# One decoder layer on eight cores: the first conditioning group moves from VectorE to TensorE, and the loads of the second go ahead of a weight unit

## The chip, the cores and the metric

The kernel runs on the 8 cores of one Trainium2 chip, all with the same program and each with its own 64 of the 512 tokens. The metric is the device time of the slowest core, in microseconds (us).

## The reference, cut to what matters

The layer computes, for x (1, 512, 1024) and one vector c (1, 1024):

```python
c_act = jax.nn.silu(c)
cond = (c_act @ w_cond[l] + b_cond[l])[:, None, :]                 # 1024 -> 6 * 1024
shift1, scale1, gate1, shift2, scale2, gate2 = jnp.split(cond, 6, axis=-1)
u1 = x * (1.0 + scale1) + shift1
mix = hybrid_mixer(u1, w_in[l], ..., w_out[l])
x = layer_norm(DEEPNORM_ALPHA * x + (1.0 + gate1) * mix, ln1_g[l], ln1_b[l])
u2 = x * (1.0 + scale2) + shift2
ffn = peer_ffn(u2, w_query[l], sub_keys1[l], sub_keys2[l], expert_u[l], expert_v[l])
x = layer_norm(DEEPNORM_ALPHA * x + (1.0 + gate2) * ffn, ln2_g[l], ln2_b[l])
```

The mixer projects u1 by `w_in`, runs a short gated convolution beside a state-space layer (convolution, SiLU, chunked scan), and projects by `w_out`. The channel mixer `peer_ffn` scores 8 heads against 2 x 128 keys, picks 16 of 16384 experts per head and token, and gathers their rows.

## The kernel before, in words

Everything is float32 and written engine by engine, with semaphores by hand; each engine runs its own list in the order of the code.

**Conditioning.** `w_cond` comes as 48 units of 128x1024 (512 KB), 8 for each of six groups. Groups 0 and 1 (`FIRST`, `SECOND`) are shift 1 and scale 1, each group the columns that one half of the model dimension needs. VectorE adds up a group: `cond_units` (L582 to L594) multiplies each unit by a column of silu(c) and adds it to `csum`, one 128x1024 instruction each, counted by `cond_used`. What is left is a sum over partitions, which TensorE does: `cond_columns` (L978) multiplies eight 128x128 blocks of `csum` by a column of ones and so gets the values as columns in bank 7; `gate_halves` (L987) does the two gate groups as rows. VectorE adds the bias (`half_columns`, L596; `fold_columns` for shift 2 and scale 2, L703) and applies shift and scale to the chunks of x, `xT`, in L620 and L624.

**Weights.** The projections' weights are 38 units of 1 MB (`w_all`), each two pieces. Units 0 to 3 have a place of their own (`early`), the rest a ring of ten (`raw`); units 14 and up wait until their slot has been consumed (semaphore `piece`). SyncE's queue issues them in order (L275 on), behind the first 16 conditioning units, which lie in ring slots that are free so early. POOL's queue brings the other conditioning units into four slots of their own (L353), once VectorE has summed the first 16.

**The order around the change.** SyncE issues: the 8 units of group 0, the first half of x, weight unit 0, 4 units of group 1, weight unit 1, 4 units of group 1, the second half of x, weight units 2, 3 and on. TensorE (L1097 on): columns of group 0, half tiles 0 to 2, columns of group 1, half tiles 3 to 5, then dt rows (L1057), the remaining conv tiles (`xbc_tile`, L1013) in the order 6, 10, 7, 11, 8, 9, with the dt matmuls (L1063) ahead of tile 7. A half tile (`half_tiles`, L994) is 8 matmuls 128x512: half of the contraction of two of the conv tiles 0 to 5. Half tiles 0 to 2 need the first half of x, scaled by group 0, and units 0, 0 and 1; half tiles 3 to 5 need the second half and units 1, 2 and 2. Conv tiles are done when `piece` counts them; ScalarE takes the last tap of each, VectorE the other three (L634).

**Later.** The short convolution, the scan, the gate z and the output projection (`out_unit`, L1242) follow on TensorE; then the norm: VectorE's sums (L833 on), `halves_together` (L1263), ScalarE's rstd (`ln_rstd`, L495), x turned (L1274), scaled by the folded columns of shift 2 and scale 2 (L847, L848), the query projection (L1291). From the first index on, POOL gathers 64 times 1 MB of expert rows (L362), which VectorE and TensorE consume.

## Time and profile before

| | us |
|---|---|
| median of 3 runs | 443.94 |
| the three runs | 443.94, 475.58, 443.29 |
| the profiled execution | 443.54 |
| its span, slowest core (6) | 441.8 |
| spans of the 8 cores | 431.7 to 441.8 |

The span runs from a core's first instruction to its last; the rest of the execution's time lies outside. Rows of the trace are of core 6 where they name no other. Line numbers are those of the kernel before. A float32 matmul stands in the trace as two records, so x48 is 24 matmuls; the last columns of a row tell how long the engine had been idle before it, and what ended that.

### The profile page before, as it was taken

How to read it: one execution, taken by the hardware profiler on the slowest of the kernel's cores; microseconds unless marked ns; L12 is line 12 of the kernel's file. 1: busy time of each engine (PE TensorE's matmuls, PEld its weight loads, DVE VectorE, ACT ScalarE, POOL GpSimd, SP SyncE). 2: the span in 40 equal slices, each digit the busy share in tenths (PEclk: the TensorE clock that was granted, in tenths of full speed). 3: DMA queues.
4: the chain of work that ended last, by engine and by line, in shares of the span. 5: the costliest groups of instructions: out<-in, count | busy, mean ns of one | idle time of the engine just before them, and what ended most of it. 6: DMA issues, size and time to landing. Idle time of an engine off the chain costs nothing.

```text
span 441.8 us, 3476 instructions; the slowest of 8 cores (431.7 to 441.8 us)
## 1 busy us (share of the span) xinstructions
PE 318.2 (72%) x1124; PEld 117.6 (27%) x1124; DVE 256.5 (58%) x590; ACT 70.8 (16%) x165; POOL 96.2 (22%) x124
## 2 busy tenths in 40 slices
PE   0189899999999999987535676544584476956662
PEld 0144443554436334354201022000130011110110
DVE  2655339949615546440847854698844885563653
ACT  1000013633311013211300031000210013100001
POOL 6000210001100000100512314434251332254400
PEclk9999999889899999977855668555596565565656
DMA  6999999997799999999999998999979999899970
GB/s 174 346 327 319 315 333 342 339 343 261 220 296 357 335 299 327 247 335 356 332 336 344 337 349 268 327 339 328 352 245 317 336 347 363 303 287 322 341 309 24
DMA packets 24866, 136.76 MB, mean 310 GB/s; under 512 B 4616, under 2 KB 4744, under 8 KB 11408
## 3 DMA queue, kind: packets, MB, share of 16 engines
q0 software_dynamic: 13824, 83.89, 56.0%
q1 hardware_dynamic: 8928, 52.32, 35.8%
q10 hardware_dynamic: 2096, 0.32, 0.4%
q8 instruction: 9, 0.15, 0.1%
q14 instruction: 9, 0.07, 0.1%
HBM read 136.26 MB, written 0.26 MB: 309 GB/s over the span
## 4 chain that ended last, share of the span: by engine, by line
DMA 39%; PE 33%; DVE 12%; issue 6%; SPq 4%; POOL 2%; ACT 2%; POOLq 0%; DVEq 0%
DMA expert_rows<-in_uv,expert_index 23%; PE banks L1333 7%; PE banks L1023 7%; DMA cond_raw<-in_w_cond 6%; PE banks L1013 6%; DMA weights<-in_w_all 5%; DMA weights<-in_w_cond 5%; SPq L253 4%; PE banks L1291 2%; DVE conv_sums L634 2%; DVE cond_sums L591 2%; POOL expert_rows L362 2%; PE banks L1042 2%; PE banks L1031 2%; PE banks L1343 1%
## 5 line engine op out<-in xcount | busy, mean ns | idle before, releaser
L1333 PE MATMUL banks<-expert_rows,act_of_token 128*64 128x512 f32 x256 | 109.9, 968 | 85.2 <-DVE act_of_token L932 85.1
L945 DVE CUSTOM_DVE_ANT_0 expert_rows<-expert_rows,u_twice 128x1024 f32<-128x1024 f32 x64 | 78.3, 1223 | 59.5 <-DMA expert_rows<-in_uv,expert_index 59.2
L362 POOL DMA_INDIRECT expert_rows<-in_uv,expert_index x64 | 71.4, 1115 | 154.3 <-PE banks L1333 118.1
L1333 PEld LDWEIGHTS banks<-expert_rows,act_of_token 128*64 128x64 f32 x256 | 18.8, 190 | 170.2 <-DVE act_of_token L932 160.1
L253 POOL DMA_DIRECT2D cond_raw<-in_w_cond x32 | 17.3, 541 | 165.1 <-DVE cond_sums L591 128.6
L1003 PE MATMUL banks<-xT,early_weights 128*128 128x512 f32 x96 | 44.0, 620 | 3.0 <-DMA early_weights<-in_w_all 1.6
L591 DVE SCALAR_TENSOR_TENSOR cond_sums<-cond_raw,c_act,cond_sums 128x1024 f32<-128x1024 f32 x28 | 35.8, 1279 | 7.3 <-DMA cond_raw<-in_w_cond 7.1
L548 ACT ACTIVATE act<-h 128x1 f32<-128x1 f32 x64 | 12.6, 201 | 153.0 <-DVE h L945 152.9
L1023 PE MATMUL banks<-weights,u_own 128*66 128x512 f32 x64 | 29.9, 623 | 0.0
L634 DVE SCALAR_TENSOR_TENSOR conv_sums<-banks,ssm_conv_w,conv_sums 128x511 f32<-128x511 f32 (+3 forms) x36 | 23.9, 670 | 8.5 <-ACT conv_sums L391 7.4
L932 DVE TENSOR_SCALAR act_of_token<-own_token,act,gates 128x64 f32<-128x64 f32 x64 | 20.8, 326 | 12.3 <-ACT act L548 10.2
L1003 PEld LDWEIGHTS banks<-xT,early_weights 128*128 128x128 f32 x96 | 19.0, 200 | 26.5 <-issue 23.8
L983 PE MATMUL banks<-ones,cond_sums 128*128 128x1 f32 x64 | 10.3, 291 | 20.5 <-DVE cond_sums L591 20.5
L591 DVE SCALAR_TENSOR_TENSOR cond_sums<-weights,c_act,cond_sums 128x1024 f32<-128x1024 f32 x14 | 18.0, 1284 | 9.7 <-DMA weights<-in_w_cond 9.5
L1291 PE MATMUL banks<-weights,u_T 128*64 128x512 f32 x64 | 20.2, 788 | 2.6 <-DMA weights<-in_w_all 2.6
L1013 PE MATMUL banks<-xT,weights 128*128 128x68 f32 (+1 forms) x64 | 17.8, 434 | 0.0
L1013 PE MATMUL banks<-xT,early_weights 128*128 128x512 f32 x32 | 17.1, 696 | 0.0
L983 PEld LDWEIGHTS banks<-ones,cond_sums 128*128 128x128 f32 x64 | 10.2, 249 | 21.7 <-issue 21.7
L724 DVE TENSOR_TENSOR x_weighted<-banks,state_weight 128x512 f32<-128x512 f32 (+1 forms) x8 | 5.1, 684 | 15.6 <-PE banks L1130 9.1
L1248 PE MATMUL banks<-weights,y_mix 128*64 128x512 f32 x64 | 14.1, 594 | 0.0
L1023 PEld LDWEIGHTS banks<-weights,u_own 128*66 128x66 f32 x64 | 8.9, 144 | 17.7 <-issue 17.6
L1013 PEld LDWEIGHTS banks<-xT,weights 128*128 128x128 f32 x64 | 9.6, 191 | 8.5 <-issue 8.5
(222 smaller groups left out, 274.8 us busy)
## 6 DMA issues: line engine op xcount, KB each, us to landing
weights<-in_w_all SPq DMA_DIRECT2D x34, 1024.0 KB, 20.3
cond_raw<-in_w_cond POOLq DMA_DIRECT2D x32, 512.0 KB, 11.9
weights<-in_w_cond SPq DMA_DIRECT2D x16, 512.0 KB, 15.9
early_weights<-in_w_all SPq DMA_DIRECT2D x4, 1024.0 KB, 24.8
xT<-in_xT SPq DMA_DIRECT2D x2, 1024.0 KB, 19.6
keys<-in_keysT SPq DMA_DIRECT2D x1, 1024.0 KB, 14.4
expert_rows<-in_uv,expert_index POOLq DMA_INDIRECT x64, 11.5
gate_rows<-in_b_cond SPq DMA_DIRECT2D x4, 128.0 KB, 29.5
```

What stands on the lines that cost most here:

```text
L253: eng.dma_start(cond_unit(i), a["w_cond"][i]).then_inc(cond_signal(i)[0], 16)
L362: pool.indirect_dma_start(uv[:, i % SLOTS, :], None, a["uv"], bass.IndirectOffsetOnAxis(ap=eidx[:, j, k:k + 1], axis=0))\
L591: ins = dve.scalar_tensor_tensor(out=o, in0=w, scalar=cact[:, 1, k:k + 1], in1=o, op0=ALU.mult, op1=ALU.add)
L634: ins = dve.scalar_tensor_tensor(out=o[:, lost:], in0=src, scalar=ssw[:, m, k:k + 1], in1=o[:, lost:], op0=ALU.mult, op1=ALU.add)
L932: dve.tensor_scalar(diag[:, i % 2, :], sel[:, :], acol[:, i:i + 1], gates[:, i // TOPK, i % TOPK:i % TOPK + 1], ALU.mult, ALU.mult)\
L945: dve.tensor_tensor_reduce(u, u, xd[:, :], 1.0, 0.0, ALU.mult, ALU.add, hcol[:, i:i + 1])\
L983: ins = pe.matmul(bank[7][:, c:c + 1], csum[:, g % 3, i * P:(i + 1) * P], ones[:, 0:1], start=True, stop=True)
L1003: ins = pe.matmul(bank[first + i][:, :], piece(q)[:, (4 * i + kk) * P:(4 * i + kk + 1) * P], xT[:, k, :], start=(k == 0), stop=(k == KD - 1))
L1013: ins = pe.matmul(bank[m % HALVED][:, 0:ts.stop - ts.start], piece(m)[:, k * P:(k + 1) * P], xT[:, k, ts], start=(k == 0), stop=(k == KD - 1))
L1023: ins = pe.matmul(o[0:rows, :], uo[:, k, SCR - rows:], piece(q0 + i)[:, kk * 512:(kk + 1) * 512], start=(k == 0), stop=(k == KD - 1))
L1291: ins = pe.matmul(bank[1][half(p), :], u2T[:, 4 * u + kk, :], unit(Q0 // 2 + 2 * j + u)[:, kk * 512:(kk + 1) * 512], start=(i + u == 0), s ...
L1333: ins = pe.matmul(bank[2][half(h), :], diag[:, i % 2, :], uv[:, i % SLOTS, D + h * 512:D + (h + 1) * 512], start=(i == 0), stop=(i == TILE ...
```

## The change

1. Group 0 is no longer summed by VectorE. `first_rows` multiplies each unit, as it lands, by the column of silu(c), broadcast to 32 columns: two matmuls 32x512 per unit, into partitions 0 to 31 and 32 to 63 of bank 7. ScalarE copies these rows to `crows` (`rows_out`), and `rows_to_columns` turns them: 4 matmuls by columns of the identity. VectorE's units are counted from 8 on, hence `summed`.
2. SyncE loads weight unit 0 as two pieces with a semaphore each, then all 8 units of group 1, then the second half of x, and then weight unit 1. TensorE does half tiles 0 and 1, the columns of group 1, and then half tiles 2 to 5.
3. Shift 2 and scale 2 are no longer turned by 8 column matmuls each. `norm_rows` sums both over partitions as rows, 4 matmuls 32x512 with 32 columns of ones, between output units 5 and 6; ScalarE copies bank 1, and `rows_to_columns` turns them with 4 matmuls.

```diff
@@ sync
-                load_unit(sp, 0)
-                load_cond(sp, KD, 4)
-                load_unit(sp, 1)
-                load_cond(sp, KD + 4, 4)
+                for h, done in enumerate((first_loaded, e_loaded[0])):
+                    sp.dma_start(piece(h), a["w_all"][0][:, h * D:(h + 1) * D]).then_inc(done, 16)
+                load_cond(sp, KD, KD)
                 load_x(1)
-                for n in range(2, UNITS):
+                for n in range(1, UNITS):
...
-                        sp.wait_ge(s["cond_used"], 2 * (slot_of(n) - HELD_FROM) + 2)
+                        held = 2 * (slot_of(n) - HELD_FROM) + 2
+                        sp.wait_ge(*((s["direct"], held) if held <= KD else (s["cond_used"], summed(held))))
@@ gpsimd
-                pool.wait_ge(s["cond_used"], AHEAD)
+                pool.wait_ge(s["cond_used"], summed(AHEAD))
@@ scalar
-                act.wait_ge(s["cond_used"], KD)
+                def rows_out(signal, rows, o):
+                    act.wait_ge(*signal)
+                    act.activation(crows[0:rows, :], o[0:rows, :], ACT.Copy).then_inc(s["crow_out"], 1)
+                rows_out((s["direct"], KD), 2 * 32, bank[7])
...
+                rows_out((s["crow_mm"], 1), P, bank[1])
                 ln_rstd(0)
@@ vector
                 for h in range(2):
-                    cond_units(KD * h, KD)
+                    if h:
+                        cond_units(KD, KD)
                     half_columns(h)
...
-                    dve.wait_ge(s["cond_mm"], 4)
+                    dve.wait_ge(s["cond_mm"], 3)
@@ tensor
-                def cond_columns(g):
...
+                def first_rows():
+                    pe.wait_ge(s["cact"], 1)
+                    for k in range(KD):
+                        pe.wait_ge(h_loaded[k], 16)
+                        for h in range(2):
+                            ins = pe.matmul(bank[7][32 * h:32 * h + 32, :], cact[:, 1, k:k + 1].to_broadcast([P, 32]),
+                                            cond_unit(k)[:, h * 512:(h + 1) * 512], start=(k == 0), stop=(k == KD - 1))
+                        ins.then_inc(s["direct"], 1)
+                def rows_to_columns(n, rows, columns):
+                    pe.wait_ge(s["crow_out"], n)
+                    for j in range(4):
+                        ins = pe.matmul(columns(bank[7], j), crows[0:rows, j * P:(j + 1) * P], ident[0:rows, 0:rows:32],
                                         start=True, stop=True)
                     ins.then_inc(s["cond_mm"], 1)
+                def norm_rows():
+                    pe.wait_ge(s["cond_used"], summed((SCALE2 + 1) * KD))
+                    for q in range(4):
+                        ins = pe.matmul(bank[1][32 * q:32 * q + 32, :], ones[:, 0:32],
+                                        csum[:, (SHIFT2 + q // 2) % 3, (q % 2) * 512:(q % 2 + 1) * 512],
+                                        start=True, stop=True)
+                    ins.then_inc(s["crow_mm"], 1)
...
-                cond_columns(FIRST)
-                for q in range(HALVED // 2):
-                    half_tiles(q)
+                first_rows()
+                pe.wait_ge(s["consts"], CONSTS)
+                rows_to_columns(1, 2 * 32, lambda o, j: o[:, 0:2 * KD].rearrange("p (a k) -> p a k", a=2)[:, :, j])
+                half_tiles(0)
+                half_tiles(1)
                 pe.wait_ge(s["cond_out"], 1)
-                cond_columns(SECOND)
+                second_columns()
+                half_tiles(2)
                 for q in range(HALVED // 2, HALVED):
                     half_tiles(q)
...
+                    if n == KD - 3:
+                        norm_rows()
...
-                cond_columns(SHIFT2)
+                rows_to_columns(2, P, lambda o, j: o[:, SHIFT2 * KD:GATE2 * KD].rearrange("p (q j) -> p q j", j=4)[:, :, j])
                 halves_together(0)
-                cond_columns(SCALE2)
```

SyncE's queue at the start of the program, before (`weights<-in_w_cond` are conditioning units, `early_weights` weight units 0 to 3):

```order
2 L253 DMA weights<-in_w_cond 128x1024 x8
3 L268 DMA xT<-in_xT 128x2048
4 L234 DMA early_weights<-in_w_all 128x2048
5 L253 DMA weights<-in_w_cond 128x1024 x4
6 L234 DMA early_weights<-in_w_all 128x2048
7 L253 DMA weights<-in_w_cond 128x1024 x4
8 L268 DMA xT<-in_xT 128x2048
9 L234 DMA early_weights<-in_w_all 128x2048 x2
```

and now:

```order
2 L258 DMA weights<-in_w_cond 128x1024 x8
3 L273 DMA xT<-in_xT 128x2048
4 L279 DMA early_weights<-in_w_all 128x1024 x2
5 L258 DMA weights<-in_w_cond 128x1024 x8
6 L273 DMA xT<-in_xT 128x2048
7 L239 DMA early_weights<-in_w_all 128x2048 x3
```

Weight unit 1 has moved behind the second four units of group 1 and the second half of x; unit 0 is two transfers.

TensorE at its start, before (L983 are the columns of a group, L1003 the half tiles, 8 matmuls each) and now (L994 `first_rows`, L1002 the turn, L1011 the columns of group 1, L1043 the half tiles):

```order
-L983 MATMUL banks<-ones,cond_sums 128x1 x8
-L1003 MATMUL banks<-xT,early_weights 128x512 x24
-L983 MATMUL banks<-ones,cond_sums 128x1 x8
-L1003 MATMUL banks<-xT,early_weights 128x512 x24
-L1057 MATMUL banks<-xT,w_dt 16x512 x8
...
+L994 MATMUL banks<-weights,c_act 32x512 x16
+L1002 MATMUL banks<-identity,cond_rows 128x2 x4
+L1043 MATMUL banks<-xT,early_weights 128x512 x16
+L1011 MATMUL banks<-ones,cond_sums 128x1 x8
+L1043 MATMUL banks<-xT,early_weights 128x512 x32
+L1097 MATMUL banks<-xT,w_dt 16x512 x8
```

Half tile 2 stands behind the columns of group 1 instead of ahead of them: 16 and 32 matmuls around the columns instead of 24 and 24.

TensorE at the end of the output projection, before (L1248 output units, L1266 and L1267 the norm's means, L1274 the turn of x) and now (L1291, L1019 `norm_rows`, L1002 their turn, L1311, L1312, L1318):

```order
-L1248 MATMUL banks<-weights,y_mix 64x512 x20
-L983 MATMUL banks<-ones,cond_sums 128x1 x8
-L1266 MATMUL banks<-half_mean_var,mean_of_halves 128x2
-L1267 MATMUL banks<-half_mean_var,half_difference 128x1
-L983 MATMUL banks<-ones,cond_sums 128x1 x8
-L1274 MATMUL banks<-identity,residual 128x128 x4
...
+L1291 MATMUL banks<-weights,y_mix 64x512 x12
+L1019 MATMUL banks<-cond_sums,ones 32x512 x4
+L1291 MATMUL banks<-weights,y_mix 64x512 x8
+L1002 MATMUL banks<-identity,cond_rows 128x4 x4
+L1311 MATMUL banks<-half_mean_var,mean_of_halves 128x2
+L1312 MATMUL banks<-half_mean_var,half_difference 128x1
+L1318 MATMUL banks<-identity,residual 128x128 x4
```

The summing over partitions stands ahead of the last two output units, and no group's columns stand any more between the means and the turn of x.

## Rows read from the trace of the kernel before

**Rows 1.** The page, the span in 40 equal slices of 11.0 us.

```profile
DMA  6999999997799999999999998999979999899970
GB/s 174 346 327 319 315 333 342 339 343 261 220 296 357 335 299 327 247 335 356 332 336 344 337 349 268 327 339 328 352 245 317 336 347 363 303 287 322 341 309 24
```

**Rows 2.** The chain that ended last: start us, us, what.

```profile
112.64 2.64 PE banks L1078 x20
...
177.43 22.44 DMA weights<-in_w_all
```

**Rows 3.** Windows: us, busy PE, PEld, DVE, ACT, POOL, granted clock, DMA share, GB/s.

```profile
86.00:88.00 2.00, 2.00 (x5) 0.97 (x4) 1.97 (x3) 0.60 (x1) 0.00 (x0) 0.50 1.00 338
...
105.00:113.00 8.00, 8.00 (x26) 3.66 (x22) 7.02 (x12) 0.96 (x3) 1.46 (x3) 1.00 0.48 154
```

**Rows 4.** SyncE's queue, timeline and waits (us in total, times, longest).

```profile
36.09 27.72 SPq L234 DMA_DIRECT2D weights<-in_w_all  x9
...
SPq L234 <- PE banks L1013: 48.9, 1, 48.9
```

**Rows 5.** Timeline, PE, core 6: start us, us, what, idle before and releaser.

```profile
25.61 23.15 PE L1003 MATMUL banks<-xT,early_weights 128*128 128x512 f32 x48 [1.59 <-DMA early_weights<-in_w_all]
48.60 1.84 PE L983 MATMUL banks<-ones,cond_sums 128*128 128x1 f32 x16
51.85 20.84 PE L1003 MATMUL banks<-xT,early_weights 128*128 128x512 f32 x48 [1.41 <-DVE xT L624]
72.62 1.91 PE L1057 MATMUL banks<-xT,w_dt 128*16 128x512 f32 x16
...
84.29 1.39 PE L1063 MATMUL banks<-dt_head,dt_rows 128*128 128x16 f32 x8 [0.97 <-ACT dt_rows L413]
85.95 9.97 PE L1013 MATMUL banks<-xT,early_weights 128*128 128x512 f32 x16
```

**Rows 6.** The same of core 1.

```profile
52.13 23.84 PE L1003 MATMUL banks<-xT,early_weights 128*128 128x512 f32 x48 [1.41 <-DVE xT L624]
75.90 1.91 PE L1057 MATMUL banks<-xT,w_dt 128*16 128x512 f32 x16
...
87.62 7.13 PE L1013 MATMUL banks<-xT,early_weights 128*128 128x512 f32 x16
...
104.34 7.13 PE L1013 MATMUL banks<-xT,weights 128*128 128x512 f32 x16
```

**Rows 7.** Cores, from first to last instruction.

```profile
core 1: 440.7 us, clock 0.771
...
core 6: 441.8 us, clock 0.770
```

**Rows 8.** Timeline, VectorE, the sums of groups 0 and 1.

```profile
12.43 7.91 DVE L591 SCALAR_TENSOR_TENSOR cond_sums<-weights,c_act,cond_sums 128x1024 f32<-128x1024 f32 x6 [1.43 <-DMA weights<-in_w_cond]
...
43.38 1.28 DVE L591 SCALAR_TENSOR_TENSOR cond_sums<-weights,c_act,cond_sums 128x1024 f32<-128x1024 f32 x1 [0.32 <-DMA weights<-in_w_cond]
```

**Rows 9.** Timeline, PE, output units and queries.

```profile
181.72 8.80 PE L1248 MATMUL banks<-weights,y_mix 128*64 128x512 f32 x40
...
199.96 5.80 PE L1291 MATMUL banks<-weights,u_T 128*64 128x512 f32 x16 [2.56 <-DMA weights<-in_w_all]
```

**Rows 10.** Timeline, ScalarE, a copy of 128x512 out of a bank.

```profile
161.93 0.60 ACT L478 ACTIVATE x_tokens<-banks 128x512 f32<-128x512 f32 x1 [1.12 <-PE banks L1159]
```

**Rows 11.** DMA issues at 22.99 us (core 6) and 22.48 us (core 1): KB, us to landing.

```profile
xT<-in_xT SPq DMA_DIRECT2D x1, 1024.0 KB, 23.7
...
xT<-in_xT SPq DMA_DIRECT2D x1, 1024.0 KB, 25.7
```

**Rows 12.** POOL's first loads; its DMA queue in 48 to 52 and 56 to 60 us.

```profile
45.32 2.37 POOL L253 DMA_DIRECT2D cond_raw<-in_w_cond  x4 [35.38 <-DVE cond_sums L591]
...
q0 software_dynamic: 49, 0.20, 13.2%
...
q0 software_dynamic: 194, 0.72, 54.5%
```

More of the change, by code:

```diff
@@ L75, with summed @@
 XA_AFTER, KEYS_AFTER = 16, 29
+def summed(i):
+    return i - KD
 def slot_of(n):
@@ L110, in layer @@
         cact = sb("c_act", [P, 2, KD])
[L111 removed]
+        bcond, cond, crows = sb("b_cond", [P, 48]), sb("cond", [P, 48]), sb("cond_rows", [P, 512])
         fold, ln1c = sb("fold", [P, 2, KD]), sb("ln1_columns", [P, 2, KD])
@@ L183, in layer @@
         w_loaded = [sem(f"w_loaded{i}") for i in range(RING)]
-        e_loaded = [sem(f"early_loaded{i}") for i in range(EARLY)]
+        e_loaded, first_loaded = [sem(f"early_loaded{i}") for i in range(EARLY)], sem("first_piece_loaded")
         h_loaded = [sem(f"held_cond_loaded{i}") for i in range(AHEAD)]
@@ L251, in load_cond @@
                 if i >= AHEAD + C_RING:
-                    eng.wait_ge(s["cond_used"], i - C_RING + 1)
+                    eng.wait_ge(s["cond_used"], summed(i - C_RING + 1))
                 eng.dma_start(cond_unit(i), a["w_cond"][i]).then_inc(cond_signal(i)[0], 16)
@@ L301, in _ @@
                         sp.dma_start(keys[:, :, :], a["keysT"]).then_inc(s["keys_in"], 16)
-                sp.wait_ge(s["cond_used"], 6 * KD)
+                sp.wait_ge(s["cond_used"], summed(6 * KD))
                 for r, name in enumerate(("ln1_g", "ln1_b", "ln2_g", "ln2_b")):
@@ L584, in cond_units @@
                         dve.wait_ge(*cond_signal(i))
-                        if k == 0 and g >= 3:
-                            dve.wait_ge(*((s["cond_mm"], 1), (s["cond_mm"], 2), (s["gate_mm"], 2))[g - 3])
+                        if k == 0 and g > SHIFT2:
+                            dve.wait_ge(*((s["cond_mm"], 2) if g == SCALE2 else (s["gate_mm"], 2)))
                         if k == 0:
@@ L593, in cond_units @@
                         ins.then_inc(s["cond_used"], 1)
-                        dve.wait_ge(s["cond_used"], i + 1)
+                        dve.wait_ge(s["cond_used"], summed(i + 1))
                 def half_columns(h):
@@ L975, in _ @@
             def _(pe):
-                pe.wait_ge(s["consts"], CONSTS)
-                def cond_columns(g):
-                    pe.wait_ge(s["cond_used"], KD * (g + 1))
-                    for i in range(KD):
-                        c = (i // 4) * KD + 4 * g + i % 4 if g < GATE1 else KD * g + i
-                        ins = pe.matmul(bank[7][:, c:c + 1], csum[:, g % 3, i * P:(i + 1) * P], ones[:, 0:1],
+                def first_rows():
[6 more added lines that the diff above has]
+                        ins.then_inc(s["direct"], 1)
@@ L984, in cond_columns, with second_columns @@
+                def rows_to_columns(n, rows, columns):
+                    pe.wait_ge(s["crow_out"], n)
+                    for j in range(4):
+                        ins = pe.matmul(columns(bank[7], j), crows[0:rows, j * P:(j + 1) * P], ident[0:rows, 0:rows:32],
                                         start=True, stop=True)
                     ins.then_inc(s["cond_mm"], 1)
+                def second_columns():
+                    pe.wait_ge(s["cond_used"], summed(2 * KD))
+                    for i in range(KD):
+                        c = (i // 4) * KD + 4 + i % 4
+                        ins = pe.matmul(bank[7][:, c:c + 1], csum[:, 1, i * P:(i + 1) * P], ones[:, 0:1],
+                                        start=True, stop=True)
+                    ins.then_inc(s["cond_mm"], 1)
@@ L987, in gate_halves @@
+                def norm_rows():
[3 more added lines that the diff above has]
+                                        csum[:, (SHIFT2 + q // 2) % 3, (q % 2) * 512:(q % 2 + 1) * 512],
+                                        start=True, stop=True)
+                    ins.then_inc(s["crow_mm"], 1)
                 def gate_halves(g, o):
-                    pe.wait_ge(s["cond_used"], KD * (g + 1))
+                    pe.wait_ge(s["cond_used"], summed(KD * (g + 1)))
@@ L994, in half_tiles @@
                 def half_tiles(q):
-                    unit_wait(pe, q // 2)
+                    if q < 2:
+                        pe.wait_ge(e_loaded[0] if q else first_loaded, 16)
+                    else:
+                        unit_wait(pe, q // 2)
                     second, first = q // (HALVED // 2), 2 * (q % (HALVED // 2))
```

3 lines of the change are left out of this document (1 added, 2 removed).

## The prediction, made before the changed kernel ran

> **What bounds the kernel now.** I read the page's slices first: the DMA engines are at 9 or above in nearly every slice, with one hole near 99 to 121 us (the digits 7, 9 and 261, 220 GB/s) [rows 1]. The chain that ended last says what made the hole: up to 112.64 us it runs through TensorE's projections, and from 177.43 us through one weight transfer of 22.4 us [rows 2]. The windows put the hole at 105 to 113 us, DMA share 0.48, with PE busy all 8 us [rows 3]; SyncE's queue issues nothing after 63.8 us (36.09 + 27.72) for the 48.9 us that the list of its waits gives to PE line 1013 [rows 4]. So ring slots come free only when PE has finished the twelfth conv tile, at 112.64 us; from there PE works without a gap to 177 us, and the DMA stream to the end. Whatever moves PE's 112.64 us moves the rest by about as much.
>
> The eight cores confirm it. PE's tile work ends at 112.6 us on core 6 [rows 2] and at 104.34 + 7.0 = 111.3 us on core 1 [rows 6], and these two are the slowest, 441.8 and 440.7 us [rows 7]; core 1's remaining 329.4 us is as long as core 6's 329.2. A core that reached this point later, but at the same time as the others, would end later by the same.
>
> Now PE's early stage, core 6 [rows 5]. It starts the half tiles (each is 4 matmuls on each of 2 tiles, 128x512) at 25.61, when weight unit 0 lands, does 24 matmuls in 23.15 us, the second columns in 1.84, waits 1.4 for VectorE, does 24 more in 20.84 us: 0.868 us each at the fast rate, and 23.15 - 20.84 = 2.3 us lost to a slow start. At 83.3 us it waits 0.97 us for ScalarE's dt rows, and the tile after that takes 9.97 instead of 7.13 us, because the granted clock is 0.50 (1.2 of 2.4 GHz) at 86 to 88 us [rows 3]. Core 1 reached this place 3.3 us later (75.90), waited for nothing, and kept 7.13 [rows 6].
>
> **The change, part by part.**
>
> *First group on PE.* VectorE loses 8 of its sums, from 7.9 to 20.34 us; it was paced by the landings and then by itself (6 in 7.91 us, the last from 19.06) [rows 8]. PE gets 16 matmuls 32x512, two column strips at a time. Matmuls on separate strips overlap: 8 of 16x512, four at a time, take 1.91 us [rows 5], and 20 of 64x512, two at a time, 8.80 us [rows 9], so a pair costs 0.88 us fast and 1.75 slow. Bounds: last row sum at 19.06 + 0.88 = 19.9, or, slow from the third unit on, 12.43 + 6 x 1.75 = 22.9. A ScalarE copy (0.6 for 128x512 [rows 10]), four turning matmuls (eight records, half of the columns' sixteen in 1.84 [rows 5]: 0.9 fast, 1.84 slow) and VectorE's columns and first x chunk (about 1.2) put the first usable chunk at 22.6 to 26.5.
>
> *Unit 0 in two pieces.* The first 512 KB lands 1.6 us before 25.6, at 24.0. So half tiles 0 and 1 (16 x 0.868 + 2.3 = 16.2 us) run from 24.0 to 26.5 and end between 40.2 and 42.7.
>
> *Second group ahead of unit 1.* In the old order the sixteenth conditioning unit lands at 43.3 (VectorE takes it at 43.38 [rows 8]). With 1 MB less ahead of it, at the 315 to 327 GB/s of this stretch [rows 1], that is 3.3 us earlier: 40.0, summed at 41.3. PE does the columns in 1.84 (3.7 at half the clock), ending 43.2 to 46.4 (the latter from 42.7). But weight unit 1 now comes last, behind x's second half: the bytes ahead are the same as ahead of that x half before, which landed at 22.99 + 23.7 = 46.7 [rows 11]. Half tile 2 needs it. I take 47.3, with 0.6 for the POOL loads below. Everything gained until then is hidden under this wait; even the slow bound, 46.4, is.
>
> From 47.3 PE has 32 matmuls to do where it had 24 from 51.85: 27.8 us, plus 2.3 for a slow start, because it idled some 4 us with eight tiny matmuls inside (on core 1, 1.84 us of them and 1.41 idle sufficed: 23.84 instead of 20.84 [rows 6]). End: 77.4, against 72.62 before. Bounds: 75.1 if the clock holds and nothing delays the unit; the upper is with the rivals.
>
> What this buys back on core 6: the 0.97 us wait and the slow tile. VectorE's conv tiles follow at about 64 us and ScalarE's dt rows are out near 84, under PE's xbc tile. Core 1's course without waits [rows 6] is 75.90 to 87.62, 11.7 us; so tile 7 starts at 89.1, against 85.95 (+3.15), and gets 9.97 - 7.13 = 2.84 us back: core 6's 112.64 becomes 112.95. On core 1 there is nothing to buy back: its x half landed at 22.48 + 25.7 = 48.2 [rows 11], so 48.8 + 30.1 = 78.9, against 75.90: +3.0 us. I take these two for the range of the others. The slowest core becomes core 1, 440.7 + 3.0 = 443.7, or core 6, 442.1.
>
> *POOL's loads.* They wait for VectorE's sums, and are issued at about 42.0 instead of 45.32. In the old run its share of the engines is 13.2% in 48 to 52 us and 54.5% only in 56 to 60 [rows 12]. Shifted 3.3 us, that is 13% from about 44.5 to 48, some 0.4 to 0.6 us on unit 1. VectorE gets those units earlier, which costs nothing since its conv tiles then wait for PE.
>
> The Trainium skill's page "DMA: Bandwidth & Descriptors", section "Queues, rings and completion order", says that each DMA engine takes turns, packet by packet, between the queues with work. By that POOL would have half of every engine from its issue; the row of 48 to 52 us, 13%, disagrees for the first four microseconds, that of 56 to 60 us, 54.5%, agrees. The sum by it is the second rival below.
>
> *Norm rows.* Removed: two groups of eight tiny matmuls, 1.84 us each at the fast rate [rows 5]. Added: 4 matmuls 32x512 before the last two output units (0.95, half of the 1.91 row), a ScalarE copy while it has nothing else, 4 tiny ones (0.9). The output sums end about 1.0 later; the turn of x no longer waits for the second group behind it in PE's order, and the fold is done earlier. I take the two as level. PE waits 2.56 us for the query weights there in any case [rows 9], so this costs nothing; without that cover it would be -1.8 (both groups gone from the path, the rows on it: 0.95 + 0.9 - 3.7) to +1.0 us.
>
> **Sum.** +1.9 us on the slowest core's span (441.8 to 443.7). The profiled run took 443.54, that is 1.7 outside the span, and lies 0.4 under the median 443.94. 443.54 + 1.9 = 445.4; with the median's offset 445.8. I say 445.5.
>
> **Rivals.**
> *A. Faster: the clock holds across the wait, and unit 1 is on time.* For: core 6 kept it over 3.2 us of columns and idling [rows 5]. Against: the wait is now twice as long. Core 6 would finish the tiles at 46.7 + 27.8 + 11.7 + 23.85 (112.64 - 85.95 - 2.84) = 110.1, 2.6 us earlier, core 1 level: slowest span 440.7, time 442.4.
> *B. Slower: POOL's loads take half of the engines from their issue at 42.* The 4.7 us left to 46.7 become 9.4, unit 1 lands at 51.4, 4.1 later than I take. For: the share of 54.5% later on. It decides from a share of about a quarter up (4.7 x 1/3 = 1.6 us). Time 445.5 + 4.1 = 449.6.
> *C. The clock falls again at tile 7.* The 68-column tile and the tiny dt matmuls stand before it as ever; against: core 1, without a wait, kept it [rows 6]. 2.8 more: 448.3.
> *D. The change does not reach the end.* Bytes are the same and the DMA engines near full; a few microseconds late at 113 are given back by transfers that then meet less. For: slices of 350 GB/s and more stand beside slices of 300 later on [rows 1]. Against: cores 1 and 6 took equally long from there. Time 443.9.
>
> **Chances.** Forecast 0.50 (its own range 444 to 447.5), A 0.17, B 0.10, C 0.10, D 0.13. The range 441.0 to 450.0 holds all five with the spread between runs (443.29 and 443.94) and leaves the tails out. About 2% is what a measurement of this kernel tells from no change; 2% is 8.9 us, beyond every case: faster 0.02, slower 0.04, same 0.94.
>
> **What would show it.** Right: PE idle before half tile 2, ended by the DMA of unit 1, at 45 to 49 us on every core; the dt matmuls at 75 to 79; no wait for dt rows and a tile 7 of 7.1 us on cores 4, 6 and 7; the twelfth tile done at 112 to 115 on all cores; the first gather no earlier than before. Wrong: PE's second run of half tiles beginning before 45; a DMA hole that ends before 110; a wait of PE that names VectorE or ScalarE there; the gap before the query matmuls ended by VectorE.

## The result, and the profile after

The changed kernel takes 446.05 us (median of 42 runs, 443.88 to 453.57), the kernel before 443.99 us (42 runs, 440.72 to 475.58). The ratio is 1.0054, with a 95% interval of 1.0036 to 1.0072: 2.1 us slower by the medians and 2.4 by the ratio, within the 2% that a measurement tells from no change, but not zero. In some executions of every kernel here, whatever it does, one die shows a lower granted clock and the time is longer; ratios, intervals and mean times leave them out, the medians hold all. The profiled execution took 445.63 us, its slowest core 443.9 [of before: rows 7].

The spans of the changed kernel, from first to last instruction:

```profile
core 0: 435.9 us, clock 0.772
core 1: 443.5 us, clock 0.766
...
core 3: 443.9 us, clock 0.760
...
core 6: 433.7 us, clock 0.781
```

Core 1 went from 440.7 to 443.5, but core 6, the slowest before, ends 8 us earlier and core 3 is the slowest, with core 1 close by. Which core is the slowest changes from execution to execution: over all that were measured, each of the eight is it at least once. The chain that ended last, of the changed kernel (core 3; start us, us, what):

```profile
22.36 24.79 DMA early_weights<-in_w_all
47.19 29.16 PE banks L1043 x64
76.35 1.84 PE banks L1097 x16
```

These three answer to what stood behind [rows 2]: the end now hangs on one transfer, weight unit 1, until 47.19 us, and then on PE alone. Its timeline says the same (PE, core 3, changed kernel; the last columns are the idle time before and its releaser):

```profile
20.57 1.02 PE L1002 MATMUL banks<-identity,cond_rows 64*128 64x2 f32 x8 [0.78 <-ACT cond_rows L380]
23.51 17.02 PE L1043 MATMUL banks<-xT,early_weights 128*128 128x512 f32 x32 [1.91 <-DMA early_weights<-in_w_all]
...
41.48 1.92 PE L1011 MATMUL banks<-ones,cond_sums 128*128 128x1 f32 x16 [0.96 <-DVE cond_sums L602]
47.19 29.16 PE L1043 MATMUL banks<-xT,early_weights 128*128 128x512 f32 x64 [3.79 <-DMA early_weights<-in_w_all]
76.28 1.91 PE L1097 MATMUL banks<-xT,w_dt 128*16 128x512 f32 x16
...
104.72 7.13 PE L1053 MATMUL banks<-xT,weights 128*128 128x512 f32 x16
```

Beside [rows 5]: half tiles from 23.5 instead of 25.6, the second columns done at 43.4 instead of 50.4, and then 3.79 us of idling, ended by the DMA of unit 1. By the dt rows, at 76.28 instead of 72.62, the whole early gain is gone. Before, there was a wait for ScalarE at 83.3 us and a slow tile of 9.97; now PE works from 47.19 on without a gap. The windows (us; busy PE, PEld, DVE, ACT, POOL; granted clock; DMA share; GB/s) and POOL's DMA queue in 44 to 48 us:

```profile
44.00:48.00 4.00, 0.81 (x1) 0.50 (x2) 2.55 (x8) 0.64 (x1) 0.57 (x1) 0.50 0.79 276
48.00:50.00 2.00, 2.00 (x4) 0.76 (x3) 0.00 (x0) 0.00 (x0) 0.00 (x0) 0.50 0.92 354
86.00:88.00 2.00, 2.00 (x22) 1.95 (x21) 1.85 (x3) 0.90 (x2) 0.00 (x0) 1.00 1.00 330
105.00:113.00 8.00, 8.00 (x27) 4.12 (x26) 6.65 (x9) 1.45 (x3) 1.58 (x3) 1.00 0.62 215
```

```profile
q0 software_dynamic: 14, 0.06, 3.9%
```

The granted clock is at its lower level, 1.2 GHz, when unit 1 lands, and it is full at 86 to 88, where [rows 3] had 0.50. The DMA hole before 113 us is there as before, less deep (share 0.62 instead of 0.48). POOL's queue, whose loads are issued at 41.99 instead of 45.32 [rows 12], took 3.9% of the engines' time in these four microseconds around unit 1's landing on core 3; on the eight cores it is 2.2 to 18.8%, 8% on average.

### The profile page after: what moved, and what is told of

Its sections match the earlier page's. It is cut to its first block, busy times and chain, and to the rows that moved or that the text cites. A ratio compares the mean times of both kernels' runs of the same rounds, so it can differ in the third digit from the quotient of the medians.

```text
span 443.9 us, 3480 instructions; the slowest of 8 cores (433.7 to 443.9 us)
## 1 busy us (share of the span) xinstructions
PE 322.0 (73%) x1132; PEld 112.7 (25%) x1132; DVE 247.1 (56%) x582; ACT 71.8 (16%) x167; POOL 95.9 (22%) x124
## 4 chain that ended last, share of the span: by engine, by line
PE 39%; DMA 37%; DVE 9%; issue 5%; SPq 5%; POOL 2%; ACT 1%; POOLq 0%; DVEq 0%
DMA expert_rows<-in_uv,expert_index 24%; PE banks L1053 7%; PE banks L1063 7%; PE banks L1043 7%; PE banks L1377 6%; DMA early_weights<-in_w_all 6%; DMA weights<-in_w_all 5%; SPq L258 4%; PE banks L1335 2%; POOL expert_rows L367 2%; DMA cond_raw<-in_w_cond 2%; PE banks L1082 2%; PE banks L1071 2%; PE banks L1387 1%; DVE expert_rows L957 1%
## 5 line engine op out<-in xcount | busy, mean ns | idle before, releaser
L957 DVE CUSTOM_DVE_ANT_0 expert_rows<-expert_rows,u_twice 128x1024 f32<-128x1024 f32 x64 | 78.3, 1224 | 59.5 <-DMA expert_rows<-in_uv,expert_index 59.0
L1043 PE MATMUL banks<-xT,early_weights 128*128 128x512 f32 x96 | 46.2, 645 | 5.7 <-DMA early_weights<-in_w_all 5.7
L602 DVE SCALAR_TENSOR_TENSOR cond_sums<-cond_raw,c_act,cond_sums 128x1024 f32<-128x1024 f32 x28 | 35.8, 1279 | 8.5 <-DMA cond_raw<-in_w_cond 8.4
L1043 PEld LDWEIGHTS banks<-xT,early_weights 128*128 128x128 f32 x96 | 19.8, 208 | 30.6 <-issue 24.2
L994 PE MATMUL banks<-weights,c_act 128*32 128x512 f32 x32 | 10.1, 756 | 9.7 <-DMA weights<-in_w_cond 9.7
L1291 PE MATMUL banks<-weights,y_mix 128*64 128x512 f32 x64 | 14.3, 595 | 0.0
L401 ACT ACTIVATE conv_sums<-banks,ssm_conv_w 128x512 f32<-128x512 f32 (+1 forms) x12 | 7.4, 623 | 33.7 <-PE banks L1043 17.8
```

What stands on the lines that cost most here:

```text
L602: ins = dve.scalar_tensor_tensor(out=o, in0=w, scalar=cact[:, 1, k:k + 1], in1=o, op0=ALU.mult, op1=ALU.add)
L957: dve.tensor_tensor_reduce(u, u, xd[:, :], 1.0, 0.0, ALU.mult, ALU.add, hcol[:, i:i + 1])\
L1043: ins = pe.matmul(bank[first + i][:, :], piece(q)[:, (4 * i + kk) * P:(4 * i + kk + 1) * P], xT[:, k, :], start=(k == 0), stop=(k == KD - 1))
L1291: ins = pe.matmul(bank[4][half(h), :], ymix[:, 2 * n + p, :], unit(OUT0 // 2 + n)[:, p * D + h * GW:p * D + (h + 1) * GW], start=(n + p == ...
```

## One rule for the twelfth tile

With all 14 traces that exist at the end (before, changed and twelve experiments, 8 cores each), the end of PE's twelfth conv tile can be read from two other times: when PE starts the dt rows (`banks<-xT,w_dt`), and when VectorE starts its first conv sums (`conv_sums<-banks`). On 77 of the 112 cores the first VectorE row stands at least 6.1 us ahead of the dt rows, and the twelfth tile ends 35.4 to 35.8 us after the dt rows began. On 33 cores that lead was under 5.7 us, and all 33 took longer, up to 47.2 us; seen from VectorE's row it is 41.8 to 45.6 us on them, and on no core is it less than 41.8. The two cores left, with leads of 5.8 and 5.9 us, took 37.6 and 36.0.

The rows say where the two chains meet: at the dt matmuls (`banks<-dt_head`), which need the dt rows that ScalarE copies out behind VectorE's conv sums. VectorE and then ScalarE, core 6 of the kernel before:

```profile
66.03 1.28 DVE L591 SCALAR_TENSOR_TENSOR cond_sums<-cond_raw,c_act,cond_sums 128x1024 f32<-128x1024 f32 x1 [0.88 <-DMA cond_raw<-in_w_cond]
67.36 4.54 DVE L634 SCALAR_TENSOR_TENSOR conv_sums<-banks,ssm_conv_w,conv_sums 128x511 f32<-128x511 f32 x6
```

```profile
81.24 0.72 ACT L397 ACTIVATE xb_channels<-conv_sums,ssm_conv_b 128x512 f32<-128x512 f32 x1 [2.04 <-DVE conv_sums L634]
81.87 2.37 ACT L413 ACTIVATE dt_rows<-banks 16x512 f32<-16x512 f32 x4
```

The dt rows are out at 84.24, which is 16.9 us after VectorE's first conv sums, as on 86 of the 112 cores (never less). PE, where nothing holds it, is at the dt matmuls 10.5 us after it began the dt rows, and needs 24.9 us from there to the end of the twelfth tile at the full clock, up to 28.4 where its idling had cost it the clock. So the chains are level at a lead of 16.9 - 10.5 = 6.4 us, and 16.9 + 24.9 is the 41.8. On every core with a lead under 6 us PE has a wait there that names VectorE's `conv_sums` or ScalarE's `dt_rows`; the wait of 0.97 us in [rows 5] is one of them. And what VectorE's first conv sums had waited for is in its row before them: on all 112 cores the sum of group 2 just ahead of them had waited for its DMA, and only in e8 did the conv sums then wait once more, for the tap of their own tile. So the place has two bounds: PE with its early weights, and VectorE with the units of group 2 that POOL's queue brings. The rule was read out of all these traces together, after the last run; no expectation below states it as a whole (e9's first rival names the second bound), and no run was made to test it.

The means over the cores of one profiled execution each (us), with the ratio of the times to those of the kernel before on the same chip. "Lead short" counts the cores with more than 35.8 us from the dt rows to the end of the tile.

| kernel | half tiles with unit 1 | dt rows | first conv sums | 12th tile ends | lead short | ratio and 95% interval |
|---|---|---|---|---|---|---|
| before | | 73.5 | 66.9 | 111.0 | 4 | 1 |
| changed | 46.8 | 76.3 | 66.0 | 111.7 | 0 | 1.0054 (1.0036 to 1.0072) |
| e1 | 45.4 | 74.8 | 68.1 | 111.2 | 2 | 1.0009 (0.9968 to 1.0051) |
| e2 | 49.6 | 79.4 | 68.8 | 114.9 | 0 | 1.0060 (1.0013 to 1.0106) |
| e3 | | 75.0 | 68.3 | 111.8 | 3 | 1.0001 (0.9959 to 1.0043) |
| e4 | | 73.5 | 70.2 | 114.0 | 7 | 1.0054 (1.0017 to 1.0091) |
| e5 | 51.2 | 78.8 | 68.9 | 114.2 | 0 | 1.0025 (0.9986 to 1.0063) |
| e6 | 45.3 | 75.2 | 67.7 | 111.2 | 1 | 0.9979 (0.9935 to 1.0023) |
| e7 | 48.6 | 78.4 | 72.6 | 116.1 | 4 | 1.0124 (1.0069 to 1.0180) |
| e8 | 53.5 | 83.7 | 70.9 | 119.1 | 0 | 1.0132 (1.0059 to 1.0205) |
| e9 | | 73.0 | 69.9 | 114.2 | 8 | 1.0039 (1.0008 to 1.0071) |
| e10 | | 73.7 | 69.4 | 113.3 | 5 | 1.0042 (1.0012 to 1.0072) |
| e11 | 48.6 | 78.3 | 68.2 | 113.7 | 0 | 1.0032 (1.0010 to 1.0053) |
| e12 | 49.3 | 79.0 | 69.1 | 114.5 | 1 | 1.0012 (0.9984 to 1.0040) |

e1 to e4 were measured on one chip, e5 to e8 on a second, e9 to e12 on a third, before and changed together in an earlier measurement whose chip is not on record. One trace is a sample: e11 is the changed kernel again, and its tile ends 2 us later than in the first trace; e4 has the instructions of before up to there, and its tile ends 3 us later. Only differences larger than that, or ones with a row that names the wait, are leaned on.

## The experiments

**e1: unit 1 ahead of x's second half.** Only the order of SyncE's loads in the changed kernel:

```diff
                 load_cond(sp, KD, KD)
+                load_unit(sp, 1)
                 load_x(1)
-                for n in range(1, UNITS):
+                for n in range(2, UNITS):
```

> The changed kernel with one swap on SyncE: weight unit 1 ahead of the second half of x. Theory (unit 1's landing holds half tile 2 and everything behind it): unit 1 lands 3.3 us earlier, at 42 to 45; half tile 2 starts right behind the columns of group 1, at 43 to 45, the idle time there falls from 3 to 4 us to under 1, and the slow start of 2.3 us mostly goes; dt matmuls at 71 to 74 instead of 75 to 78; on cores that then wait for the dt rows 1 us comes back as a wait, on some the slow tile 7. Time 2 to 4 us under the changed kernel, 442 to 444. Rival D (the early stage does not reach the end): stage markers move, the time does not, 446. Rival (the second half of x becomes the late one): half tile 3 waits for VectorE, nothing gained.

448.18 us, ratio 1.0009. PE, core 4 of e1:

```profile
44.44 1.92 PE L1012 MATMUL banks<-ones,cond_sums 128*128 128x1 f32 x16 [2.56 <-DVE cond_sums L603]
46.65 29.43 PE L1044 MATMUL banks<-xT,early_weights 128*128 128x512 f32 x64 [0.29 <-DMA early_weights<-in_w_all]
76.01 1.91 PE L1098 MATMUL banks<-xT,w_dt 128*16 128x512 f32 x16
```

The wait for the unit is 0.29 instead of 3.79 us; what is left ahead of the half tiles is the columns of group 1. The dt rows start 4.7 us earlier than in e2, which was measured beside it with the wait in place, and the twelfth tile ends 3.6 us earlier. The mean time is 447.5 us against 449.8 in e2, 2.3 us less (95% interval 1.0 to 3.6). e2 also has the norm groups as columns, which no run here showed to cost anything. The slow start stayed on six cores (29.4 to 30.8 us, 29.43 in the row); on the two where PE had only 2.2 and 2.7 us between its two runs of half tiles, they took 27.7 us. As one of the forecasts of this run had it, on two cores the wait for the dt rows came back.

**e6: the same, and the norm groups as columns again.** The edit is that of e1 with that of e2 (next).

> Part 1, unit 1 ahead of the second half of x, and the norm as columns: both suspected costs gone. Theory: half tile 2 at 43 to 46, output sums 1.0 us earlier than with the rows, time 2 to 4 us under the changed kernel and 0 to 2 under the kernel before. Rival (the early stage's gain is taken back by slow clocks and by the dt wait, as the first such run suggests): level with the kernel before.

448.06 us, ratio 0.9979 (0.9935 to 1.0023), on another chip than e1, with the same stage times within 0.4 us. It is the fastest of all by its ratio, and level with the kernel before within its interval. Beside e5, on the same chip, its mean time is 2.0 us less (0.6 to 3.4). Against the kernel before, both the theory (0 to 2 us faster) and the rival (level) lie within the interval.

**e8: unit 1 behind unit 2 as well.** The wait is made longer by one more unit ahead of it:

```diff
                 load_x(1)
+                load_unit(sp, 2)
+                load_unit(sp, 1)
-                for n in range(1, UNITS):
+                for n in range(3, UNITS):
```

> The changed kernel with the suspected wait doubled: weight unit 2 ahead of unit 1. Theory: unit 1 lands 3.3 us later, at 49 to 51, half tiles, dt rows and the twelfth tile each 3.3 us later, and the time by 2.5 to 3.3: 448.5 to 449.5 on a chip where the changed kernel takes 446. Rival D (given back later): markers move, the time by less than 1.

455.61 us, ratio 1.0132 (1.0059 to 1.0205; six runs only, so it is slower, but by how much is uncertain). PE, core 1 of e8:

```profile
44.06 1.92 PE L1013 MATMUL banks<-ones,cond_sums 128*128 128x1 f32 x16 [1.89 <-DVE cond_sums L604]
56.18 30.22 PE L1045 MATMUL banks<-xT,early_weights 128*128 128x512 f32 x64 [10.20 <-DMA early_weights<-in_w_all]
86.33 1.91 PE L1099 MATMUL banks<-xT,w_dt 128*16 128x512 f32 x16
```

The half tiles that need the unit began at 53.5 us on average. On the same chip unit 1 landed at 48.8 in e5 and 48.6 in e7: it came about 5 us later, where 1 MB at the rates of [rows 1] takes 3.3. POOL's loads have a larger share of the engines by then; that this is the difference was not tried apart. The later dt rows pass unchanged to the twelfth tile (83.7 + 35.4 = 119.1), and to the end: between e5 and e8, on one chip, the tile ends 4.9 us later and the mean time is 4.8 us longer (interval 2.2 to 7.5; that the two numbers agree so well is luck). So a delay at this place is not absorbed by the stream behind it. The cores of single traces say the same: among the eight of one kernel, a core whose tile ends 1 us later starts its first gather 1.1 us later on average, and ends 1.4 us later (correlation 0.92 and 0.75 over the 112 cores).

**e7: POOL's loads held until unit 1 has landed.**

```diff
                 pool.wait_ge(s["cond_used"], summed(AHEAD))
+                pool.wait_ge(e_loaded[1], 16)
```

> The changed kernel, POOL's first conditioning loads held until weight unit 1 has landed. Theory (POOL's loads cost unit 1 0.4 to 0.6 us): unit 1 lands 0 to 0.6 us earlier, group 2's sums 4 to 5 us later, the conv tiles may wait for them; time level with the changed kernel within 1. Rival B (POOL takes half of the engines from its issue): unit 1 lands 3 to 4 us earlier.

453.69 us, ratio 1.0124. Unit 1 landed at 48.6 us on average of the cores; in e5, on the same chip and with POOL's loads going ahead, at 48.8. From the landing of x's second half to that of unit 1 it took 3.6 us in e7 and 3.5 in e5. So those loads did not delay it by anything that can be seen. What the hold did is in VectorE's and PE's rows of core 2 of e7:

```profile
63.47 0.75 DVE L601 TENSOR_SCALAR cond_sums<-cond_raw,c_act 128x1024 f32<-128x1024 f32 x1 [12.82 <-DMA cond_raw<-in_w_cond]
...
76.21 2.31 DVE L647 SCALAR_TENSOR_TENSOR conv_sums<-banks,ssm_conv_w,conv_sums 128x511 f32<-128x511 f32 x3
```

```profile
79.19 1.91 PE L1098 MATMUL banks<-xT,w_dt 128*16 128x512 f32 x16
...
90.21 3.07 PE L1054 MATMUL banks<-xT,weights 128*128 128x68 f32 x16 [2.04 <-DVE conv_sums L647]
```

VectorE idles 12.82 us for the first unit of group 2, does four sums ahead of its first conv sums (76.21, a lead of 3.0 us), and PE has to wait for it. Four cores have a short lead, and the latest tile of the eight ends at 121.8 us instead of 116.5 in e5. The expectation had said that the conv tiles may wait, and had put the time level within 1 us; it came out 4.5 us above e5. This was the first sign of the second bound.

**e5: the wait filled with four matmuls.** They use data that is there and write a bank that is overwritten later:

```diff
                 second_columns()
+                for k in range(4):
+                    pe.matmul(bank[6][:, :], piece(0)[:, k * P:(k + 1) * P], xT[:, k % 4, :], start=True, stop=True)
                 half_tiles(2)
```

> The changed kernel with four 128x512 matmuls more, into an unused bank, between the columns of group 1 and half tile 2; their result is overwritten, they only fill the wait for unit 1 (3.5 us at the fast rate in a wait of 3 to 4). Theory (2.3 us of the loss is the slow start behind the wait, the rest the landing): half tile 2 starts when unit 1 lands, as in the changed kernel, and half tiles 2 to 5 take 27.7 us instead of 29.2 to 30.6; time 1.5 to 2 us under the changed kernel. Rival (the landing alone counts): 27.7 us as well but no change in time. If the fill is late, half tile 2 starts up to 1 us later and the gain is that much less.

449.80 us, ratio 1.0025. PE, cores 1 and 4 of e5:

```profile
43.52 3.09 PE L1011 MATMUL banks<-ones,cond_sums 128*128 128x1 f32 x16 [1.60 <-DVE cond_sums L602]
46.47 5.85 PE L1146 MATMUL banks<-xT,early_weights 128*128 128x512 f32 x8
52.16 27.63 PE L1043 MATMUL banks<-xT,early_weights 128*128 128x512 f32 x64
...
42.73 1.92 PE L1011 MATMUL banks<-ones,cond_sums 128*128 128x1 f32 x16 [1.61 <-DVE cond_sums L602]
44.51 3.68 PE L1146 MATMUL banks<-xT,early_weights 128*128 128x512 f32 x8
48.02 27.63 PE L1043 MATMUL banks<-xT,early_weights 128*128 128x512 f32 x64
```

With the fill, the 32 half-tile matmuls take 27.63 us on every core; without it they took 29.2 to 30.6 in the changed kernel, 29.6 on average, and 29.8 in e7 on the chip of e5. That measures the slow start: 1.9 to 2.2 us. But on core 1 the fill itself ran mostly at the lower clock (5.85 us instead of 3.68; granted clock 0.60 in 46.5 to 52.0 us, against 1.00 on core 4 in 44.5 to 48.0), as on seven of the eight cores (5.4 to 6.4 us), and it pushed the half tiles back: unit 1 lands at 48.8 us on average, they begin at 51.2. The dt rows come no earlier (78.8 on average, 78.4 in e7 on the same chip), so nothing is won.

**e3: group 0 on PE alone.** Of the change only its first part: the loads in the order of before, unit 0 whole, norm groups as columns.

```diff
-                cond_columns(FIRST)
+                first_rows()
+                pe.wait_ge(s["consts"], CONSTS)
+                rows_to_columns(1, 2 * 32, lambda o, j: o[:, 0:2 * KD].rearrange("p (a k) -> p a k", a=2)[:, :, j])
                 for q in range(HALVED // 2):
                     half_tiles(q)
```

> The kernel before with part 1 alone: group 0 on TensorE, unit 0 whole, loads and half tiles in the old order, norm as columns. Theory: x's first chunk is ready 2 us earlier, but the half tiles still start when unit 0 lands at 25.6, so the time is that of the kernel before, 444.0 within 0.5. Rival (the work on TensorE itself costs, by a bank or by the clock): above 445. Rival (VectorE's sums did hold the start): up to 1 us faster, 443.

447.62 us, ratio 1.0001 (0.9959 to 1.0043): this part costs and brings nothing that can be measured, that is, less than some 2 us.

**e2: the changed kernel with the norm groups as columns; e4: the kernel before with the norm groups as rows.** e2, cut to its core (e4 is the reverse, put into the kernel before):

```diff
-                    if n == KD - 3:
-                        norm_rows()
...
-                rows_to_columns(2, P, lambda o, j: o[:, SHIFT2 * KD:GATE2 * KD].rearrange("p (q j) -> p q j", j=4)[:, :, j])
+                norm_columns(SHIFT2)
                 halves_together(0)
+                norm_columns(SCALE2)
```

> The changed kernel with part 3 undone: shift 2 and scale 2 again by eight column matmuls each. Theory of the prediction (part 3 is level, hidden under the query weights): time within 0.3 us of the changed kernel. Rival (the rows' 1.0 us before the last output units is on the path, since the query weights' cover is only 1 to 2 us and gone on two cores): output sums 1.0 us earlier, first index up to 0.9 us earlier, time 0.5 to 1 us under the changed kernel.

> The kernel before with part 3 alone. Prediction's theory: level, 444.0. Rival (1.0 us on the path of the output sums, 0.2 to 0.7 given back behind the norm): first index 0 to 0.7 us later, 444.5.

e2: 449.84 us, 1.0060. e4: 450.22 us, 1.0054. They contradict each other: taking the rows out brings nothing, putting them in costs half a per cent, and e4's interval (1.0017 to 1.0091) leaves out level. Its trace shows a loss elsewhere, but it is one execution, of 452.08 us, and so not the proof that the others lost it there too. Up to the output units it issues the same instructions as the kernel before, and yet seven cores have a short lead; on core 7 the first conv sums began at 75.8 us. POOL issued the units of group 2 at 45.5 to 48.9 us there, against 42.8 to 46.4 in the trace of before. PE, core 7 of e4:

```profile
74.17 1.91 PE L1076 MATMUL banks<-xT,w_dt 128*16 128x512 f32 x16
78.26 8.80 PE L1032 MATMUL banks<-xT,early_weights 128*128 128x512 f32 x16 [2.18 <-DVE conv_sums L636]
89.80 3.65 PE L1032 MATMUL banks<-xT,weights 128*128 128x68 f32 x16 [2.73 <-DVE conv_sums L636]
```

**e9 to e12: the early parts on the old order, and part 3 twice more.** e9 is the changed kernel with the loads and the half tiles in the order of before and the norm groups as columns; group 0 on PE and unit 0 in two pieces stay.

```diff
-                load_cond(sp, KD, KD)
+                load_cond(sp, KD, 4)
+                load_unit(sp, 1)
+                load_cond(sp, KD + 4, 4)
...
-                half_tiles(0)
-                half_tiles(1)
+                for q in range(HALVED // 2):
+                    half_tiles(q)
```

> The changed kernel with the order of loads of before (unit 1 ahead of group 2's units) and the norm groups as columns again; group 0 on PE alone and weight unit 0 in two pieces stay. Theory (the loss is the wait for weight unit 1, and the gains at the start are real where nothing waits behind them): the half tiles start at about 24 us instead of 25.6 (first piece of unit 0 lands sooner), tile 2's second half waits little or not at all for unit 1, the dt rows start up to 1.6 us earlier than in the kernel before (about 72 to 73), the 12th tile ends 0 to 1.6 us earlier: 0 to 1.6 us faster than before, ratio 0.996 to 1.000. Rival (the conversion is bound by the condition sums and the state tiles, not by when the half tiles end): half tiles early, then the same wait before tile 7, 12th tile and time level with before, 1.000. Second rival: as slow as the changed kernel, 1.005, then group 0 on PE or the pieces cost it.

450.83 us, ratio 1.0039. By the expectation e9 should have been as fast as before or faster. By the number its second rival, 1.005, is nearest, but the traces do not put the loss on the early parts themselves; they show the mechanism of its first rival, the condition sums as the bound. PE and then VectorE, core 1 of e9:

```profile
72.33 1.91 PE L1098 MATMUL banks<-xT,w_dt 128*16 128x512 f32 x16
...
85.13 3.65 PE L1054 MATMUL banks<-xT,weights 128*128 128x68 f32 x16 [3.83 <-DVE conv_sums L647]
```

```profile
61.03 0.75 DVE L601 TENSOR_SCALAR cond_sums<-cond_raw,c_act 128x1024 f32<-128x1024 f32 x1 [7.59 <-DMA cond_raw<-in_w_cond]
...
69.81 1.28 DVE L603 SCALAR_TENSOR_TENSOR cond_sums<-cond_raw,c_act,cond_sums 128x1024 f32<-128x1024 f32 x1 [1.28 <-DMA cond_raw<-in_w_cond]
71.14 4.54 DVE L647 SCALAR_TENSOR_TENSOR conv_sums<-banks,ssm_conv_w,conv_sums 128x511 f32<-128x511 f32 x6
```

PE needs no unit 1 here, starts the dt rows at 72.33, and gives it all back: VectorE had to wait for POOL's units of group 2, its conv sums begin 1.2 us before the dt rows, and PE idles 3.83 us. All eight cores have a short lead. Beside e11, on the same chip, the dt rows are 5.2 us earlier and the twelfth tile ends 0.5 us later: POOL issued the units of group 2 at 47.0 us on average instead of 43.5, and the first conv sums began at 69.9 instead of 68.2. So the wait for unit 1 costs its length only up to where the other bound lies.

e10 is e9 with the norm rows:

> As the run with unit 0 in pieces, the old order of loads and norm columns, but with the norm groups as row streams, as the change has them: it prices that part alone on the good order. Theory (the rows cost 1.0 us ahead of the residual turn, which the wait for the query weights takes back): level with its twin, within 0.3 us. Rival (the rows reach the end, as the run with them alone had it): 0.5 to 2 us above its twin, a ratio higher by 0.002 to 0.005.

450.10 us, ratio 1.0042 beside 1.0039. e11 is the changed kernel again, e12 the edit of e2 again beside it:

> The changed kernel itself, once more, as the yardstick on the chip of this job. Its first measurement gave a ratio of 1.0054 (1.0036 to 1.0072); theory: 1.003 to 1.008 here. If it comes out at 1.000, single ratios of the other runs are to be read with that uncertainty.

450.46 us, ratio 1.0032: the first result holds.

> The changed kernel with the norm groups as columns again, measured beside the changed kernel on one chip. Theory (the row streams cost nothing at the end): within 0.3 us of it, a ratio within 0.001. Rival (the row streams cost what they showed alone): 1 to 2 us below it, a ratio lower by 0.002 to 0.005.

450.57 us, ratio 1.0012 beside 1.0032, the intervals overlap. The three pairs on one chip differ, with rows minus without, by +0.0054, +0.0003 and +0.0020, 1.2 us on average; by mean times the last two are -0.4 and +0.3 us. Only e4 leaves out level, and it stays unexplained. The traces say level. From the end of the twelfth tile to the end of the output sums it takes 78.4 us on average in the eight kernels with norm rows and 77.1 in the six without, so the rows cost 1.3 us there; to the first gather it is 100.3 and 100.4, so they are given back by then.

## Why the prediction came out as it did

**Right: the wait and what ends it.** Half tile 2 was put behind the DMA of unit 1 on every core, at 45 to 49 us (47.3 on core 6, 48.8 on core 1); it began at 45.5 to 48.0, 46.8 on average, and PE's idle time there names that DMA. Slow start: 2.3 predicted, 1.9 to 2.2 by e5. The dt rows were put at 75 to 79; they began at 74.9 to 77.7, 76.3 on average. e1 and e8 moved this one transfer in both directions, and the dt rows followed.

**Right: what is bought back.** The dt wait and the slow tile are gone; tile 7 takes 7.1 us on all cores. The prediction took the wait to be PE's arriving early and did not ask what ScalarE had waited for; the rows above show that it was VectorE.

**Off in size: the twelfth tile.** The prediction took +0.3 us (core 6) and +3.0 (core 1) and expected it done at 112 to 115 on all cores. It ended at 110.3 to 113.2: four cores were earlier than that. The terms are these: the dt rows came 2.8 us later on average, and 2.0 us were bought back, since four cores of before had a short lead, (1.7 + 4.9 + 4.5 + 4.9) / 8; the prediction names three of them among its signs, but prices core 6 alone. That leaves +0.8 on average. Core 1, for which +3.0 was forecast, moved by +1.4 (111.3 to 112.7): unit 1 came to it at 48.0 and not 48.8, and its slow start was 1.7. Core 6, for which +0.3 was forecast, moved by -2.1 (112.5 to 110.3), as its dt rows began at 74.9 and not at 77.4.

**Lucky: the number.** The slowest core's span moved by 2.1 us, near the forecast's 1.9, but not by the forecast's terms. The latest tile of the eight cores moved by +0.3 (112.9 to 113.2) and the latest first gather not at all (214.0), so in this pair of traces the slowest core's loss stands behind the first gather. The prediction added the same rest, 329 us, to both of its cores and said that the eight cores confirm it; over the eight cores of before the rest is 321.9 to 329.4 us, and core 6, forecast at 442.1, ended at 433.7 with a rest of 323.4. On average over the cores the span grew by 1.8 us: 0.8 at the twelfth tile, 0.5 from there to the first gather and 0.5 behind it; the last two are no more than the scatter between two single traces, and where they stand is open. That the wait for unit 1 costs about 2 us is shown by e1 beside e2 and, with the norm groups and the fill changed as well, by e6 beside e5, and not by this pair.

**Wrong in its reasoning: "VectorE gets those units earlier, which costs nothing since its conv tiles then wait for PE".** In the changed kernel they do not wait for PE: on all eight cores the first conv sums follow a sum that had waited for POOL's unit, and only e8, with the wait made longer, has them wait for their tile. The step looked only for a cost. In the old order VectorE's conv sums are often what PE waits for, and group 2's earlier units are the change's gain there (e11 beside e9: first conv sums 1.7 us earlier, a lead of 10.0 instead of 3.1 us). The change moves the bound from VectorE's units to weight unit 1. That is how the rule accounts for e9, which without the wait was no faster, and for e7, which lost so much; no run moved VectorE's conv sums alone.

**POOL's loads (rival B).** The forecast gave them 0.4 to 0.6 us of unit 1's time from a share of 13%. The row shows 3.9% in 44 to 48 us on core 3 (2.2 to 18.8% on the eight cores), and e7, which took them away, got unit 1 only 0.2 us earlier than e5. The Trainium skill's page "DMA: Bandwidth & Descriptors", section "Queues, rings and completion order", has the engines take turns between queues with work; in these four microseconds, 3.9% against 71.4% of SyncE's queue (at most 18.8% on any core), the trace does not agree, as [rows 12] did not at 13%. That POOL's queue had packets ready all that time is not shown.

**Rival A** (clock held, unit 1 on time): half of it was tried. e1 had the unit on time, the slow start all the same on six of its cores, and was level with before. **Rival C** (clock falls again at tile 7) did not happen in 40 of 40 cores of the changed kernel, e2, e5, e8 and e11. **Rival D** (the delay is absorbed) falls with e5 and e8: 4.9 us at the twelfth tile are 2.2 to 7.5 us in the time.

**First part.** A unit's pair of matmuls on two strips, fed by one landing, takes 1.05 us where it stands alone (the row below), between the bounds of 0.88 and 1.75. The half tiles began at 24.0 us on average. Hidden, as forecast; e3 shows it alone, level. PE, core 1 of e9:

```profile
15.26 1.05 PE L995 MATMUL banks<-weights,c_act 128*32 128x512 f32 x4 [0.68 <-DMA weights<-in_w_cond]
```

**Norm rows.** Put at +1.0 ahead of the turn of x and level behind it; 1.3 and 0.0 in the traces. That they are level in the time too is likely and not settled, since e4 is not explained.

## What to carry to other kernels

When two chains meet at one instruction, plot both of their starts over all cores before you reorder loads: moving one chain's data ahead of the other's buys only the distance to the other chain, and here that distance was 0.2 us on average before the change (a lead of 6.6 against the 6.4 at which both are level) and 3.9 after it. A gain ahead of a wait for a transfer is worth nothing unless the transfer moves too, so when bytes are put ahead of a weight unit, first ask what its consumer does at the moment it would have landed. A single trace per kernel scatters by 2 to 3 us here; a rule that holds on each of 112 cores is worth more than a difference of two spans.

## What the runs showed of the hardware that was not expected

- The same instructions up to 110 us, in two measurements, gave first conv sums at 63.9 to 68.6 us (before) and at 68.6 to 75.8 us (e4): landings of POOL's units differ by several microseconds between cores and measurements, in part because POOL could issue them only later (45.5 to 48.9 us instead of 42.8 to 46.4).
- Filling a wait does not spare the slow start when the fill begins after the clock has fallen: four matmuls took 5.85 us on core 1 of e5 (granted clock 0.60) and 3.68 on core 4 (1.00), where the columns before them had run fast (1.92 instead of 3.09 us).
- One more 1 MB unit ahead of another delayed it by about 5 us (e8 beside e5 and e7) and not by 3.3.
